# Latent attention: value products of two query tiles at once, turned tiles in three buffers

### Which function is being tuned?

```python
def _mla_attend(qn, qr_rot, qr_raw, qpos, mkn, mkr, mv, kn, kr, v, kpos):
    scale = (A_NOPE + A_ROPE) ** -0.5
    s_meta = (jnp.einsum('bqhd,bmhd->bhqm', qn, mkn)
              + jnp.einsum('bqhr,bmr->bhqm', qr_raw, mkr)).astype(jnp.float32) * scale
    s_fr = (jnp.einsum('bqhd,bkhd->bhqk', qn, kn)
            + jnp.einsum('bqhr,bkr->bhqk', qr_rot, kr)).astype(jnp.float32) * scale
    visible = (kpos[None, :] // CHUNK) <= (qpos[:, None] // CHUNK)
    s_fr = jnp.where(visible, s_fr, NEG)
    prob = jax.nn.softmax(jnp.concatenate([s_meta, s_fr], axis=-1), axis=-1).astype(v.dtype)
    m = mkn.shape[1]
    return (jnp.einsum('bhqm,bmhv->bqhv', prob[..., :m], mv)
            + jnp.einsum('bhqk,bkhv->bqhv', prob[..., m:], v))
```

### What was edited?

The values of query tiles 0 and 1 are taken together, after the transposes of tile 1, and those of tiles 2 and 3 together, after those of tile 3. A key tile that both query tiles see is streamed once with 256 columns; the last key tile, which only the second query tile sees, with 128. Turned tiles lie so that the two query tiles are next to each other: key tiles 0 and 1 in ptf, key tile 2 and the mixed columns in pt_third, key tile 3 in pt_last, the meta rows in ptm. The mixed columns keep a group of value products of their own after tile 0. The output leaves PSUM in one copy of 256 columns instead of two of 128, and the copy of turned tiles becomes one to four copies, by tile. The new buffers lie where other data are not live.

```diff
--- before.py
+++ after.py
@@ -271,7 +271,9 @@
         wuv = at("wuv", [P, KL, 512], F32, p_off + 4096)
         ptf_off = wk["next"]
         ptf, _ = wt("ptf", [P, 2, 512])
-        ptm, _ = wt("ptm", [META, 256])
+        pt_last, _ = wt("pt_last", [P, 2, 128])
+        pt_third = at("pt_third", [P, 2, 256], F32, r_r)
+        ptm = at("ptm", [META, 2, 256], F32, work)
         stat, _ = wt("stat", [P, 2, 24])
         k_rope = at("k_rope", [P, KCOLS], F32, p_off + 8192 + row)
         a_end = wk["next"]
@@ -1096,8 +1098,7 @@
                                 mm = pe.matmul(ps[:, S0 + a, 0:META + 128 * (i + 1)], q_cat[:, h, 128 * i:128 * i + 128],
                                                k_cat[:, h, K_META:K_FRAME + 128 * (i + 1)], start=True, stop=True, skip_group_check=True)
                             else:
-                                if j >= 3:
-                                    pe.wait_ge(dve_done, A("dve", f"a o {j - 3}"))
+                                pe.wait_ge(dve_done, A("dve", f"a mixed {j - 3}"))
                                 pe.matmul(ps[:, S0 + a, 0:SEQ], q_cat[:, h, 384:SEQ], k_cat[:, h, K_FRAME:KCOLS], start=True, stop=True)
                                 mm = pe.matmul(ps[:, M_, META * a:META * a + META], q_cat[:, h, 384:SEQ], k_cat[:, h, K_META:K_FRAME],
                                                start=(a == 0), stop=True, skip_group_check=True)
@@ -1112,7 +1113,7 @@
                     pe.wait_ge(pool_done, A("pool", f"{br} prob {j}"))
                     if j >= 1:
                         pe.wait_ge(dve_done, A("dve", f"{br} turned {j - 1}"))
-                    if j >= 2:
+                    if j >= 2 and j % 2:
                         pe.wait_ge(dve_done, A("dve", f"{br} o {j - 2}"))
                     pb = prob_view(j, i)
                     if br == "a":
@@ -1129,27 +1130,34 @@
                                     mm = pe.transpose(ps[0:w, T0 + a, 128 + 48 * n_:176 + 48 * n_], pm[0:MIXED, a, c0:c0 + w], idn)
                     mm.then_inc(pe_done, st.done("pe", f"{br} turn {j}"))
 
-                def values(br, j):
-                    _, t, i = JOBS[br][j]
-                    pe.wait_ge(dve_done, A("dve", f"{br} turned {j}"))
-                    if j >= 1:
-                        pe.wait_ge(dve_done, A("dve", f"{br} o {j - 1}"))
-                    if br == "a":
-                        for tile in tiles_of(br, i):
-                            dst = ps[:, O_, 0:128] if tile < 4 else ps[:, M_, 0:MIXED]
-                            if tile < 4:
-                                parts = [(va[:, kt, :], lambda a, kt=kt: ptf[:, a, 128 * kt:128 * kt + 128]) for kt in range(i + 1)]
-                                parts.append((va_mix[0:META, :], lambda a: ptm[:, 128 * a:128 * a + 128]))
-                            else:
-                                parts = [(va_c[:, 0, :], lambda a: ptf[:, a, 128:176]), (va_c[:, 1, :], lambda a: ptf[:, a, 176:224]),
-                                         (va_mix[:, :], lambda a: ptf[0:MIXED, a, 224:272]),
-                                         (va_cm[:, :], lambda a: ptf[64:64 + META, a, 272:320])]
-                            for n_, (v, pt) in enumerate(parts):
-                                for a in range(2):
-                                    hc = slice(64 * (2 * t + a), 64 * (2 * t + a) + 64)
-                                    mm = pe.matmul(dst[64 * a:64 * a + 64, :], v[:, hc], pt(a),
-                                                   start=(n_ == 0), stop=(n_ == len(parts) - 1), skip_group_check=True)
-                    mm.then_inc(pe_done, st.done("pe", f"{br} values {j}"))
+                def values(j):
+
+                    _, t, i = JOBS["a"][j]
+                    pe.wait_ge(dve_done, A("dve", f"a turned {j}"))
+                    if j >= 2 and i % 2:
+                        pe.wait_ge(dve_done, A("dve", f"a o {j - 2}"))
+                    both = slice(0, 256)
+                    second = slice(128, 256)
+                    tiles = [(va[:, 0, :], lambda a: ptf[:, a, 0:256], both)]
+                    if i == 1:
+                        tiles += [(va[:, 1, :], lambda a: ptf[:, a, 384:512], second)]
+                    else:
+                        tiles += [(va[:, 1, :], lambda a: ptf[:, a, 256:512], both),
+                                  (va[:, 2, :], lambda a: pt_third[:, a, :], both),
+                                  (va[:, 3, :], lambda a: pt_last[:, a, :], second)]
+                    tiles += [(va_mix[0:META, :], lambda a: ptm[:, a, :], both)]
+                    dst = ps[:, O_, 0:256]
+                    if i == 0:
+                        dst, mixed = ps[:, M_, 0:MIXED], slice(0, MIXED)
+                        tiles = [(va_c[:, 0, :], lambda a: pt_third[:, a, 0:48], mixed), (va_c[:, 1, :], lambda a: pt_third[:, a, 48:96], mixed),
+                                 (va_mix[:, :], lambda a: pt_third[0:MIXED, a, 96:144], mixed),
+                                 (va_cm[:, :], lambda a: pt_third[64:64 + META, a, 144:192], mixed)]
+                    for n_, (v, pt, cols) in enumerate(tiles):
+                        for a in range(2):
+                            hc = slice(64 * (2 * t + a), 64 * (2 * t + a) + 64)
+                            mm = pe.matmul(dst[64 * a:64 * a + 64, cols], v[:, hc], pt(a),
+                                           start=(n_ == 0), stop=(n_ == len(tiles) - 1), skip_group_check=True)
+                    mm.then_inc(pe_done, st.done("pe", f"a values {j}"))
 
                 def prep_b(s):
                     if s == 0:
@@ -1254,8 +1262,8 @@
                             scores(br, j)
                         if 1 <= j <= n:
                             turn(br, j - 1)
-                        if j >= 2:
-                            values(br, j - 2)
+                        if j >= 2 and JOBS[br][j - 2][2] != 2:
+                            values(j - 2)
 
 
             @block.scalar
@@ -2054,26 +2062,38 @@
 
                         jj = j - 1
                         _, t, i = JOBS[br][jj]
-                        if jj >= 1:
+                        if jj >= 1 and jj % 2 == 0:
                             dve.wait_ge(pe_done, A("pe", f"{br} values {jj - 1}"))
                         dve.wait_ge(pe_done, A("pe", f"{br} turn {jj}"))
                         if br == "a":
-                            nf = 224 if i == 0 else 128 * (i + 1)
-                            dve.tensor_copy(ptf[:, :, 0:nf], ps[:, T0:T1 + 1, 0:nf]).then_inc(dve_done, st.done("dve"))
+                            turned = ps[:, T0:T1 + 1, :]
+                            col = 128 * (i % 2)
+                            for_two = ptf.rearrange("p a (k n) -> p a k n", k=2)[:, :, :, col:col + 128]
                             if i == 0:
-                                dve.tensor_copy(ptf[0:MIXED, :, 224:272], ps[0:MIXED, T0:T1 + 1, 224:272]).then_inc(dve_done, st.done("dve"))
-                                dve.tensor_copy(ptf[64:64 + META, :, 272:320], ps[0:META, T0:T1 + 1, 272:320]).then_inc(dve_done, st.done("dve"))
-                            dve.tensor_copy(ptm[:, 0:256], ps[0:META, O_, 256:512]).then_inc(dve_done, st.done("dve", f"a turned {jj}"))
-                    if j >= 2:
+                                dve.tensor_copy(ptf[:, :, 0:128], turned[:, :, 0:128]).then_inc(dve_done, st.done("dve"))
+                                dve.tensor_copy(pt_third[:, :, 0:96], turned[:, :, 128:224]).then_inc(dve_done, st.done("dve"))
+                                dve.tensor_copy(pt_third[0:MIXED, :, 96:144], turned[0:MIXED, :, 224:272]).then_inc(dve_done, st.done("dve"))
+                                dve.tensor_copy(pt_third[64:64 + META, :, 144:192], turned[0:META, :, 272:320]).then_inc(dve_done, st.done("dve"))
+                            else:
+                                dve.tensor_copy(for_two, turned[:, :, 0:256].rearrange("p a (k n) -> p a k n", k=2)
+                                                ).then_inc(dve_done, st.done("dve"))
+                            if i >= 2:
+                                dve.tensor_copy(pt_third[:, :, col:col + 128], turned[:, :, 256:384]).then_inc(dve_done, st.done("dve"))
+                            if i == 3:
+                                dve.tensor_copy(pt_last[:, :, :], turned[:, :, 384:512]).then_inc(dve_done, st.done("dve"))
+                            dve.tensor_copy(ptm[:, :, col:col + 128], ps[0:META, O_, 256:512].rearrange("p (a n) -> p a n", a=2)
+                                            ).then_inc(dve_done, st.done("dve", f"a turned {jj}"))
+                    if j >= 2 and JOBS[br][j - 2][2] == 0:
+                        jj = j - 2
+                        dve.wait_ge(pe_done, A("pe", f"{br} values {jj}"))
+                        dve.tensor_copy(oa_raw[:, JOBS[br][jj][1], META0:T], ps[:, M_, 0:MIXED]
+                                        ).then_inc(dve_done, st.done("dve", f"a mixed {jj}"))
```

(9 more changed lines are left out.)

### Where does the old version spend its time?

How to read it: one execution, slowest core, us unless ns; L and a number is a source line. 1 busy time by engine, 2 the same in 40 slices (tenths; PEclk the granted TensorE clock), 3 DMA queues, 4 the chain that set the end, 5 groups by cost and what they waited for, 6 DMA issues and landing times.

```text
span 2379.7 us, 41755 instructions
## 1 busy us (share of the span) xinstructions
PE 2311.7 (97%) x17728; PEld 2187.3 (92%) x17728; DVE 918.9 (39%) x1861; ACT 1001.0 (42%) x1895; POOL 936.5 (39%) x598
## 2 busy tenths in 40 slices
PE   7999999999999899999989999999999998999997
PEld 7899978889899899999979999788899998999997
DVE  5556455543514401001555664555344153000014
ACT  5344334433555552332344443343336555423322
POOL 2222224344665354544412222144445643645432
PEclk9999999999999999999999999999999999999999
DMA  5122221112224122222321222211222241222222
GB/s 191 49 64 60 90 66 56 52 55 79 63 81 155 54 89 83 87 89 64 123 70 52 71 67 81 67 54 54 68 66 63 86 166 39 86 89 82 88 76 79
DMA packets 59369, 187.73 MB, mean 79 GB/s; under 512 B 8048, under 2 KB 17104, under 8 KB 58672
## 3 DMA queue, kind: packets, MB, share of 16 engines
q1 hardware_dynamic: 49680, 165.62, 22.2%
q10 hardware_dynamic: 9504, 19.44, 2.6%
HBM read 170.87 MB, written 10.89 MB: 76 GB/s over the span
## 4 chain that ended last, share of the span: by engine, by line
PE 90%; DVE 6%; ACT 2%; issue 1%; POOL 1%; DMA 0%; ACTq 0%; SPq 0%; DVEq 0%; POOLq 0%
PE dense L862 42%; PE att L862 29%; PE att L937 2%; PE att L1150 2%; PE att L1076 1%; PE att L1013 1%; PE att L1096 1%; PE att L1188 1%; PE att L1017 1%; PE att L999 1%; PE dense L891 1%; PE att L1121 1%; PE att L1223 1%; DVE h_raw L1820 1%; PE att L1101 1%
## 5 line engine op out<-in xcount | busy, mean ns | idle before, releaser
L2192 POOL TENSOR_TENSOR wlo<-wraw,whi 128x1024 fp32r<-128x1024 f32 x245 | 588.6, 2410 | 609.1 <-ACT whi L1275 609.1
L862 PE MATMUL dense<-h_hi,whi 128*128 128x280 f32 x1888 | 559.1, 296 | 12.1 <-DVE cproj L1710 5.1
L862 PE MATMUL dense<-h_lo,whi 128*128 128x280 f32 x1888 | 552.1, 292 | 0.0
L862 PE MATMUL dense<-h_hi,wlo 128*128 128x280 f32 x1888 | 551.0, 292 | 0.0
L1275 ACT ACTIVATE whi<-wraw 128x1024 fp32r<-128x1024 f32 x302 | 314.9, 1051 | 291.2 <-DMA wraw<-in_w 266.9
L862 PEld LDWEIGHTS dense<-h_hi,whi 128*128 128x128 f32 x1888 | 356.7, 189 | 25.7 <-issue 13.0
L862 PEld LDWEIGHTS dense<-h_hi,wlo 128*128 128x128 f32 x1888 | 356.2, 189 | 0.6
L862 PEld LDWEIGHTS dense<-h_lo,whi 128*128 128x128 f32 x1888 | 356.6, 189 | 0.0
L862 PE MATMUL att<-h_hi,whi 128*128 128x280 f32 x1024 | 301.4, 294 | 11.8 <-ACT whi L1275 11.8
L862 PE MATMUL att<-h_lo,whi 128*128 128x280 f32 x1024 | 300.0, 293 | 0.0
L862 PE MATMUL att<-h_hi,wlo 128*128 128x280 f32 x1024 | 299.6, 293 | 0.0
(11 more groups left out here) (353 smaller groups left out, 4632.8 us busy)
## 6 DMA issues: line engine op xcount, KB each, us to landing
wraw<-in_w SPq DMA_DIRECT2D x302, 512.0 KB, 3.6
x_spill<-x ACTq DMA_DIRECT2D x2, 2240.0 KB, 7.3
x<-x_spill ACTq DMA_DIRECT2D x2, 2240.0 KB, 12.1
k_cat<-k_rope ACTq DMA_DIRECT2D x16, 212.0 KB, 3.5
x<-in_x SPq DMA_DIRECT2D x4, 560.0 KB, 6.0
out_y_out<-x SPq DMA_DIRECT2D x4, 560.0 KB, 3.1
out_c_out<-ckv SPq DMA_DIRECT2D x2, 560.0 KB, 5.4
state<-in_state ACTq DMA_DIRECT2D x8, 128.0 KB, 2.1
```

The costliest lines, as they stand in the source:

```text
L862: mm = pe.matmul(bank(u, o, hf)[0:m, :], a[:, k, o * 128:o * 128 + m], b[:, k, H[hf]], start=(k == 0 and i == 0), stop=(k == kt - 1 and i ...
L2192: pool.tensor_tensor(wlo[slot][:, :], wraw[slot][:, :], whi[slot][:, :].bitcast(F32), ALU.subtract).then_inc(pool_done, st.done("pool", f" ...
```

### How fast was the old version?

| | |
|---|---|
| time, median of 3 runs | 2380.45 us (2378.67 to 2380.99) |
| the profiled execution's own time | 2381.46 us |
| its span | 2379.7 us |
| TensorE matmul, busy | 2311.7 us (97%) |
| TensorE weight load, busy | 2187.3 us (92%) |
| VectorE, busy | 918.9 us (39%) |
| ScalarE, busy | 1001.0 us (42%) |
| GpSimd, busy | 936.5 us (39%) |
| share of the chain that ended last, values (L1150) | 2% |
| share of the chain, dense and other L862 matmuls | 71% |

### What was expected?

The prediction took TensorE to bound the kernel, busy for 125.00 of 125.00 us between 355 and 480 us. Its terms, -2.3 - 1.6 - 1.4 + 1.3 = -4.0 us, gave 2376.5 us, range 2373.0 to 2380.5.

### Faster or slower?

About level: a run takes 0.3% less time than it did.

| | before | after |
|---|---|---|
| median of 9 runs each | 2380.45 us (2378.67 to 2382.62) | 2371.94 us (2371.48 to 2375.72) |
| ratio of the runs | | 0.997, 95% interval 0.996 to 0.9981 |
| the profiled execution: time, span | 2381.46, 2379.7 us | 2371.67, 2369.9 us |

A forecast was written before the change was run, and what follows sets the result against it.

The forecast's parts named there:

- width brings nothing by itself: Value products, 28 of 128 columns becoming 16 of 256 or 128: 3,584 columns either way, so a wider product saves nothing.
- A removed group: Third query tile's value group, eight of 32 vanish: 2.3 us of fixed time and 1.6 us of breaks into dense work saved.
- Wide records: 192 value records of 256 columns: may cost up to 9 ns more each than two narrow ones, 1.3 us by estimate.
- The first tile's group loses one change: Eight value groups of the first query tile: each loses its switch to the meta rows, 8 x 0.17 = 1.4 us.
- The feared side: Extra copies of turned tiles delay VectorE's evacuation until TensorE waits: ends near 2385.5 us; chance of slower 0.07.

### Why the prediction had the direction and about half the gain

The main cause: TensorE, which was busy throughout the attention stretch but for one wait of 0.6 us near its end, changes the shape of its weights around the value products less often. One change (128 to 16 rows, 64 to 128 columns) costs about 0.15 us: with the products of the 16 meta rows moved into the middle of each group, which adds one change to each of 16 groups and leaves the products the same, every group took 0.15 us more. Grouping two query tiles takes out eight value groups with their changes on the way in, inside and out, and two changes in eight others. That and a shorter wait at the end of each layer shortened the two attention stretches from 152.0 to 148.3 us, 7.3 us, against 7.1 us by the ratio of the runs (0.997, 0.996 to 0.9981). As an estimate from these numbers, 40 changes at 0.15 us are 6.0 us; the shorter wait adds 0.8 us and the wide products 0.3 us. Which property of a change costs is open: the transposes go from 128 x 128 to 128 x 16 weights, and from there to dense work, with no break in the load queue.

The prediction said 2376.5 us, 4.0 us faster, within 2373.0 to 2380.5. The median of 2371.94 us lies 1.1 us below that range; applied to the median before, the ratio puts the kernel at 2373.3 us, just inside. Direction and main mechanism held; the size was too small by almost half, so the place just inside the range, 0.3 us from its edge, is no proof of the sum. The forecast gave 0.57 to a change within 0.2% and 0.36 to faster by over 0.2%; the second, the less likely one, came.

- *TensorE bounds the stretch and the columns stay the same, so width brings nothing by itself.* Held. With each 256-column product split in two and the groups kept, the kernel took 2372.51 us (before 2380.18) and its stretch grew by 0.3 us. Streaming 256 columns at once, the part of the change that meets the eye, carried 0.3 of 7.3 us.
- *A removed group is worth 0.29 us inside and 0.2 us at the dense unit behind it, eight times, 3.9 us.* Held: the group's 16 records are gone with 1.17 us, the dense unit behind fell from 6.35 to 6.15 us, and the longer group gained 0.85 us (1.39 to 2.24), 0.52 us net. With this group put back alone, in its eight places, the stretches gave back 4.12 us.
- *Wide records may cost up to 9 ns more each, +1.3 us.* This term failed, and its sum does not follow: 192 records at 9 ns are 1.7 us. It was scaled from dense records, 280 columns in 132 ns with weights of 128 x 128. Value records come two by two, one head in each half of the weight columns, with starts 7 ns apart, and the narrow groups had already shown 55 ns per further record of 128 columns. That measure predicts the wide groups; the narrow split shows the wide ones 0.3 us cheaper in sum, not 1.3 dearer. The estimate took the unlike row where a like one was there. It cost 1.6 us of the forecast.
- *The first tile's group loses one change, to the meta rows, 8 x 0.17 = 1.4 us.* Mis-sized. The group loses two changes, to the 16 meta rows and back to 128 rows for the mixed columns. With these products put back alone the first group grew by 0.73 us and the second shrank by 0.43: 0.30 us, 2.4 us in sum, 1.0 us more than forecast.
- *Not in the sum: the end of each layer's attention.* There TensorE waited 0.6 us for the last scaled probabilities from GpSimd. The last two-tile group of tiles 0 and 1 stands between the last scores and this wait and is 0.43 us longer than the group that stood there, so TensorE works where it had waited: 0.2 us is left. The kernel with tiles 0 and 1 taken apart has the 0.6 us again. That is 0.8 us, two layers together.
- *The feared side: VectorE's extra copies make TensorE wait.* It came to next to nothing. At the end of each layer's attention the copies now stand on the chain ahead of the awaited probabilities, but the way from the last scores over them took 11.07 us for 11.03 before. VectorE's busy time from 355 to 480 us rose from 66.30 to 69.21 us, and TensorE still had no idle time in that window.

Mended, the sum is 4.0 + 1.6 + 1.0 + 0.8 = 7.4 us, for 7.3 measured; about 0.1 us of the effect of width is counted twice in it.

The Trainium skill, "TensorEngine Tiling (Array Packing)", section "Tiling Modes", states that a change of tiling mode drains TensorE, while a change of tile within a mode does not. The trace agrees for the value groups: breaks of 0.17 to 0.39 us stand in the load queue where 128 x 64 weights give way to 16 x 64 or 128 x 128, and at most 0.07 us where the head changes from one half of the columns to the other or one key tile follows the next.

The spans of the two profiled executions differ by more, 9.8 us. Of the 2.5 us outside the attention stretches, 1.0 us lies ahead of the first, where one dense unit at 65 us took 7.94 us before and 6.39 after, at a granted clock of 0.50 (1.2 GHz) from 67 to 69 us before and 1.00 (2.4 GHz) after. Another 1.4 us lies between the two stretches and was not traced to a place. Neither is credited to the change, and no run here shows whether the change has a part in them.

### What carries over to other kernels?

On a TensorE that never idles, count the changes of weight shape (rows used, columns used) along its order of work as well as columns and instructions. In this kernel products of like shape placed next to each other saved about 0.15 us per change avoided, and merging two groups saved more than widening their products. But look for the break in the load queue first, as not every change had one. To price a merge, take the chain's group times over the number of records and split them into slope and fixed part, from rows with the same weight shape. Then look at the waits where the pipeline runs out: work moved to a later step may fill one.

### What did the runs show of the hardware?

- The changes of weight shape around the value products cost the same for rows alone (128 x 64 to 16 x 64), columns alone (128 x 64 to 128 x 128), or both: in the start times of the records, the step ahead of the first record pair of the new shape is 0.1 us longer (202 for 102 ns after a 128-column pair, 304 for 209 after a 256-column pair), and inside a group the next step is longer by 0.05 us (153 for 102). The transposes' change from 128 x 128 to 128 x 16 has no such step: 109 ns, as between two of them with 128 x 128.
- Two f32 products on different halves of the weight columns run side by side: the second head's record starts 7 ns after the first's. A pair advances every 109 ns at 128 columns and every 216 at 256. Splitting the wide products added 0.155 us per layer over 48 pairs, 3 ns a pair. The Trainium skill, "TensorE: Matmul & The Clock Gate", section "Wait — 56ns, not 53.3ns?", gives a fixed cost of about 2.5 ns per matmul at the full clock; this measurement is near it.
- A start flag reaches beyond its own columns. When the second half of 128 columns in a bank began with the flag, the sums of the first half came out wrong; with the flag on the first half alone all sums were complete, at the same stretch (148.49 us in both). That the first half's next product replaced its sum, so that key tile 0 was lost, is argued from the two runs. The Trainium skill, "PSUM — Partial Sum Buffer", section "The four PSUM rules", states that the first product of an accumulation clears the written-marks of the whole bank in the quadrants it writes; these two runs fit that.
